# Gated DeltaNet recurrence: the previous tile's mixture is turned ahead of the U products, and taken out with its gate ahead of the solver's step

## The chip, the cores and the metric

One core of a Trainium2 chip runs the whole program in one launch. The metric is device time in microseconds (us), lower is better. The engines are PE (TensorE: matmuls and transposes), DVE (VectorE), ACT (ScalarE), POOL (GpSimd) and SP (SyncE, which issues nearly all transfers here). PEld is PE's weight load, which overlaps with its matmuls.

## What is computed

The reference is one step of a two-layer streaming encoder for 2048 prompt rows and 64 sample rows. Layer 0 (latent attention and mLSTM) is not touched. Layer 1 is a gated DeltaNet, a chunked delta rule with 8 heads of width 128. Cut to its core:

```python
def gdn_chunk(S0, inp):
    q, k, v, g, beta = inp
    G = jnp.cumsum(g, axis=-1)
    decay = jnp.exp(jnp.where(incl, G[..., :, None] - G[..., None, :], -jnp.inf))
    A = beta[..., :, None] * jnp.einsum('bhlk,bhsk->bhls', k, k) * decay * strict
    sol = triangular_solve(A + I, rhs)              # rhs holds beta*v and beta*exp(G)*k
    u = sol[..., :dv] - jnp.einsum('bhlk,bhkv->bhlv', sol[..., dv:], S0)
    o = exp(G)[..., None] * (q @ S0) + ((q @ k.T) * decay) @ u
    S1 = exp(G[..., -1])[..., None, None] * S0 + (k * exp(G[..., -1:] - G)[..., None]).T @ u
    return S1, o
...
    o = rmsnorm(o, g_out) * silu(z)
    return (o @ w_out, ...)          # then x += gate * y, and a last RMSNorm
```

## The kernel before, in words

The program is a row of phases. The last, `recur`, walks over 17 tiles t = 0 to 16, 16 of 128 prompt rows and one (TS) of the 64 sample rows; the state S goes from tile to tile. No scheduler orders it: each engine has its own block of Python code, which is that engine's instruction order, and engines wait for each other on semaphores. PSUM has 8 banks; the table `BANK` gives each product its bank, and `order` lists the fills of all banks so that `count` knows the how-manieth fill of its bank a product is. `claim` on PE waits until the bank's fill before has been read ("freed"); `take` on a reader waits until it is filled.

What each engine does in tile t:

- PE: KS = k S (banks 0, 1), QS = q S (banks 2, 3), U = T R (banks 0, 1), `turn_mix(t-1)` which transposes the mixture of the tile before (mixT, banks 6, 7), dS = ke U (banks 4, 5), AU = a U (banks 2, 3). Then the output projection of tile t-1 (`project`, y0 in bank 6 and y1 in bank 7) in pieces, and between the pieces four short steps that put together the next tile's inverse T from solved 32-blocks: X32 (`couple32`) ahead of y0, T32 and T10 (`join32`) behind y0, X64 (`couple64`) amid y1, T64 (`join64`) behind it. T32 stands in bank 5, as does dS1.
- DVE: R from KS and v (in two halves c = 0, 1), `mean_x(t-2)`, o from QS, in some tiles a step of the solver, `final(t-2)` (the last norm's output row), `turned_mix(t-1)` which takes mixT out of banks 6 and 7 with the gate z, the new S from dS, o += AU, the row lengths (r_ms), `add_y` half 0, the new mixture r_mix, the copy of T32, `add_y` half 1.
- ACT takes out U, X32, T10, X64, T64, and squares o. POOL's `prepare(t+1)` scales the next tile's keys (ke) and values (vb), two multiplies of 128x1024 that start behind `mean_x`; then a power for the row lengths, and the decayed state.
- SP issues the loads of tile t+2 and the store of y(t-2), in one order, behind semaphores.

The solver inverts the 32-blocks of four tiles at a time on DVE, one of its four parts in a tile: parts 0, 1, 2, 3 in tiles 0 to 3, again in tiles 5 to 8, and again in tiles 10 to 13. Tiles 4, 9, 14, 15 and 16 have no part of it. Below, tiles 1 to 3, 5 to 8 and 10 to 13 are the eleven solver tiles (tile 0 has no mixture of a tile before).

PE's helper `products` records every KS, QS, U, dS and AU on one line (L3010); they are told apart by their operands: r_S with k_n_kT is KS, r_S with r_qT QS, r_R U, r_U with k_n_kv dS, r_U with r_aT AU. L3065 is the transpose, L3076 the projection, L3021 X32, L3031 T32, L3036 T10, L3045 X64, L3055 T64.

Of the kernel before, what the change touches and what calls it, by code (L numbers as in the profile page):

```python
# [2822 lines left out]
def recur(nc, io, sc, K):  # L2823


    with ExitStack() as ctx:
# [48 lines left out]
        order = [(n, 0) for n in LEVELS]  # L2875
        for t in range(TILES + 1):
            now, before = t < TILES, t > 0
            order += [(n, t) for n in ("KS0", "KS1", "QS0", "QS1", "U0", "U1") if now]
            order += [(n, t - 1) for n in ("mixT0", "mixT1") if before]
            order += [(n, t) for n in ("dS0", "dS1", "AU0", "AU1") if now]  # L2880
            order += [(n, t - 1) for n in ("y0", "y1") if before]
            order += [(n, t + 1) for n in LEVELS if t + 1 < TILES]
# [123 lines left out]
        def _(pe):  # L3006
            def products(name, t, c, left, right):
                o, filled_ = claim(pe, f"{name}{c}", t)
                for h in range(4 * c, 4 * c + 4):
                    mm = nc.tensor.matmul(o[:, (h - 4 * c) * P:(h - 4 * c + 1) * P], left(h), right(h), start=True, stop=True)  # L3010
                mm.then_inc(filled_, 1)
# [73 lines left out]
            for t in range(TILES):  # L3085
                u, s, got = t % 2, which(t), 16 * (t // 2 + 1)
                if t > 0:
                    pe.wait_ge(kT_in[u], 16 * ((t + 1) // 2))
                for c in GR:
                    state_is(pe, t, c)  # L3090
                    products("KS", t, c, lambda h: kT[u][:, h, :], lambda h: S[s][:, h, :])
                pe.wait_ge(qT_in[u], got)
                for c in GR:
                    products("QS", t, c, lambda h: qT[u][:, h, :], lambda h: S[s][:, h, :])
                used(pe, "T64", t)
                for c in GR:
                    pe.wait_ge(r_ready, 2 * t + c + 1)
                    products("U", t, c, lambda h: TT[u][:, h, :], lambda h: R[:, h, :])
                if t >= 1:
                    turn_mix(t - 1)  # L3100
                pe.wait_ge(ke_ready, t + 1)
                for c in GR:
                    used(pe, f"U{c}", t)
                    products("dS", t, c, lambda h: ke[u][:, h, :], lambda h: U[:, h, :])
                pe.wait_ge(aT_in[u], 2 * got)
                for c in GR:
                    products("AU", t, c, lambda h: aT[u][:, h, :], lambda h: U[:, h, :])

                more = t + 1 < TILES
                if more:  # L3110
                    couple32(t + 1)
                if t >= 1:
                    project(t - 1, 0, 0)
                    project(t - 1, 0, 1)
                if more:
                    join32(t + 1)
                if t >= 1:
                    project(t - 1, 1, 0)
                if more:
                    couple64(t + 1)  # L3120
                if t >= 1:
                    project(t - 1, 1, 1)
                if more:
                    join64(t + 1)
# [120 lines left out]
        @block.vector  # L3245
        def _(dve):
            def add_y(t, half):
                n, u = rows(t), t % 2
                w = slice(half * 512, (half + 1) * 512)
                if half == 0:  # L3250
                    dve.wait_ge(x_in[u], 16 * (t // 2 + 1))
                o, free = take(dve, f"y{half}", t)
                lanes = slice(64, 128) if t == TS and half else slice(0, n)
                nc.vector.tensor_tensor(yg[:n, w], o[lanes, :], gate[:n, which(t), w], ALU.mult).then_inc(free, 1)
                used(dve, f"y{half}", t)
                nc.vector.tensor_tensor(x[u][:n, w], x[u][:n, w], yg[:n, w], ALU.add).then_inc(x2_ready, 1)

            def mean_x(t):
                dve.wait_ge(x2_squared, t + 1)
                nc.vector.tensor_scalar(fs[:, 1:2], fs[:, 0:1], EPS, None, ALU.add).then_inc(x2_mean, 1)  # L3260

            def final(t):
                n = rows(t)
                dve.wait_ge(x2_rstd, t + 1)
                nc.vector.scalar_tensor_tensor(yo[:n, :], x[t % 2][:n, :], fs[:n, 2:3], g_fin[:n, :],  # L3265
                                               ALU.mult, ALU.mult).then_inc(y_ready, 1)

            def join32(t):
                o, free = take(dve, "T32", t)
                for r, q in PAIRS:  # L3270
                    ins = nc.vector.tensor_copy(TT[t % 2][quarter(r), :, quarter(q)], narrow(o)[quarter(r)])
                ins.then_inc(free, 1)

            def turned_mix(t):
                n = rows(t)
                dve.wait_ge(z_in[t % 2], 16 * (t // 2 + 1))
                for c in GR:
                    o, free = take(dve, f"mixT{c}", t)
                    nc.vector.scalar_tensor_tensor(mixT[:, heads(c), :n], view(o)[:, :, :n], g_half[:, 0:1], z[t % 2][:, heads(c), :n],  # L3279
                                                   ALU.mult, ALU.mult).then_inc(free, 1)  # L3280

            nc.vector.tensor_scalar(g_half[:, :], K["cols"][:, 83:84], 0.5, None, ALU.mult).then_inc(g_set, 1)
            dve.wait_ge(g_set, 1)
            solver.begin(dve)
            join32(0)
            for t in range(TILES):
                u, s = t % 2, which(t)
                for c in GR:
                    o, free = take(dve, f"KS{c}", t)
                    if t >= 1:  # L3290
                        done(dve, f"U{c}", t - 1)
                    nc.vector.tensor_tensor(R[:, heads(c), :], view(o), over(sx[:, t, 0, heads(c)]), ALU.mult).then_inc(free, 1)  # L3292
                    used(dve, f"KS{c}", t)
                    dve.wait_ge(vb_ready, t + 1)
                    nc.vector.tensor_tensor(R[:, heads(c), :], vb[u][:, heads(c), :], R[:, heads(c), :],
                                            ALU.subtract).then_inc(r_ready, 1)
                if t >= 2:
                    mean_x(t - 2)
                for c in GR:
                    o, free = take(dve, f"QS{c}", t)  # L3300
                    if t >= 1:
                        dve.wait_ge(mix_ready, t)
                    nc.vector.tensor_tensor(o_sb[:, heads(c), :], view(o), over(sx[:, t, 0, heads(c)]), ALU.mult).then_inc(free, 1)  # L3303
                for k, a in enumerate(FIRST):
                    if a <= t < a + 4:
                        solver.step(dve, k, t - a)
                if t >= 2:
                    final(t - 2)
                if t >= 1:
                    turned_mix(t - 1)  # L3310
                for c in GR:
                    o, free = take(dve, f"dS{c}", t)
                    dve.wait_ge(sd_ready, 2 * t + c + 1)
                    nc.vector.tensor_tensor(S[s][:, heads(c), :], Sd[:, heads(c), :], view(o), ALU.add).then_inc(free, 1)
                for c in GR:
                    o, free = take(dve, f"AU{c}", t)
                    used(dve, f"QS{c}", t)
                    nc.vector.tensor_tensor(o_sb[:, heads(c), :], o_sb[:, heads(c), :], view(o), ALU.add).then_inc(free, 1)
                dve.wait_ge(squared, t + 1)
                nc.vector.scalar_tensor_tensor(ms[:, GH:2 * GH], ms[:, 0:GH], 1.0 / GD, K["eq"][:, t, :],  # L3320
                                               ALU.mult, ALU.add).then_inc(o_mean, 1)
                if t >= 1:
                    add_y(t - 1, 0)
                dve.wait_ge(o_rstd, t + 1)
                nc.vector.tensor_tensor(mix[:, :, :], o_sb[:, :, :], over(ms[:, 2 * GH:]), ALU.mult).then_inc(mix_ready, 1)
                if t + 1 < TILES:
                    join32(t + 1)
                if t >= 1:
                    add_y(t - 1, 1)
            mean_x(TS - 1)  # L3330
            final(TS - 1)
            turned_mix(TS)
            add_y(TS, 0)
            add_y(TS, 1)
            mean_x(TS)
            final(TS)
# [111 lines left out]
```

## Time and profile before

| | us |
|---|---|
| median of 3 runs | 3646.35 |
| lowest, highest | 3644.28, 3647.7 |
| the profiled execution's own time | 3641.62 |
| its span (first to last instruction) | 3640.0 |
| PE busy | 3387.1 (93%) |
| DVE busy | 1841.6 (51%) |
| ACT busy | 1112.9 (31%) |
| POOL busy | 686.9 (19%) |

The profile is of one execution, and its time lies a little below the runs' median. Times inside it are us from the span's start; `recur` runs from about 3036 to the end. A busy PE may still run at the lower of its clock levels: PEclk is the granted TensorE clock as a share of full speed (1.2 and 2.4 GHz are its levels, so 0.5 and 1.0). A row "a <- b" at the end of an instruction gives its engine's idle time ahead of it and what ended that.

### The profile page before, as it was taken

The page shows a single profiled execution, that of the slowest core. Times are in us where ns is not written, and L with a number is a line of the kernel's source. Part 1 is how long each engine was busy: PE and PEld are TensorE (multiplying, and loading weights), DVE is VectorE, ACT ScalarE, POOL GpSimd, SP SyncE. Part 2 cuts the span into 40 slices and gives each one's busy share as a digit, 9 for nine tenths or more (in the row PEclk, how much of TensorE's full clock was granted, in tenths as well). Part 3 has the DMA queues.
Part 4 walks back from the last instruction along what each step waited for, and adds up shares of the span by engine and source line. Part 5 has one row for each costly group of instructions (what it writes and reads, how often), then busy time and mean ns, then how long its engine had stood idle before and what let it go on. Part 6 is the DMA issues. An engine that isn't in the chain of part 4 may idle for free. (4 is left out here: it accounts for less than half of the span.)

```text
span 3640.0 us, 49525 instructions
## 1 busy us (share of the span) xinstructions
PE 3387.1 (93%) x18689; PEld 2333.1 (64%) x18689; DVE 1841.6 (51%) x2970; ACT 1112.9 (31%) x3015; POOL 686.9 (19%) x567
## 2 busy tenths in 40 slices
PE   6999999999989999979996999999999887888888
PEld 3555555555557777755554888877788886555555
DVE  3122222222245555545555867858677384656564
ACT  1121121221135555421112533526324453222221
POOL 0000000000020000000003445444444113222231
PEclk9999999999979999989998999999999977999999
DMA  8521221221254110034322444444445588464542
GB/s 290 169 79 51 81 78 51 81 71 56 71 147 115 27 26 17 11 115 146 115 77 85 142 131 136 139 129 132 113 126 139 164 240 242 116 158 123 145 132 68
DMA packets 422191, 412.61 MB, mean 113 GB/s; under 512 B 133300, under 2 KB 356960, under 8 KB 419808
## 3 DMA queue, kind: packets, MB, share of 16 engines
q1 hardware_dynamic: 374888, 366.78, 34.9%
q10 hardware_dynamic: 40232, 19.55, 2.2%
q0 software_dynamic: 6864, 23.47, 2.2%
q8 instruction: 135, 2.21, 0.3%
q14 instruction: 72, 0.59, 0.1%
HBM read 281.72 MB, written 128.01 MB: 113 GB/s over the span
## 5 line engine op out<-in xcount | busy, mean ns | idle before, releaser
L575 PE MATMUL a_bank<-k_big,a_hT 128*128 128x512 f32 x1024 | 444.9, 592 | 0.0
L2342 DVE SCALAR_TENSOR_TENSOR d_cv<-d_xb,k_wconv,d_cv 128x512 f32<-128x512 f32 (+1 forms) x288 | 386.4, 1355 | 11.5 <-ACT d_cv L2193 3.6
L575 PEld LDWEIGHTS a_bank<-k_big,a_hT 128*128 128x128 f32 x1024 | 192.1, 190 | 229.7 <-issue 229.6
L3076 PE MATMUL r_bank<-k_w_next,r_mixT 128*128 128x512 f32 x512 | 250.6, 641 | 66.0 <-DVE r_mixT L3279 66.0
L1099 PE MATMUL c_ps<-k_big,c_q 96*128 96x512 f32 (+3 forms) x576 | 236.0, 540 | 0.0
L1550 PE MATMUL m_bank<-m_w_out,m_mixT 128*128 128x512 f32 x512 | 222.6, 593 | 0.0
L3076 PEld LDWEIGHTS r_bank<-k_w_next,r_mixT 128*128 128x128 f32 x512 | 101.0, 205 | 180.6 <-issue 111.9
L1226 ACT ACTIVATE c_prob<-c_ps,c_negmax 128x1024 f32<-128x1024 f32 (+7 forms) x200 | 170.3, 856 | 50.4 <-DVE c_negmax L1305 32.1
L1308 DVE TENSOR_REDUCE c_part<-c_ps 128x1 f32<-128x1024 f32 (+8 forms) x136 | 129.1, 972 | 102.1 <-PE c_ps L1099 83.3
L1550 PEld LDWEIGHTS m_bank<-m_w_out,m_mixT 128*128 128x128 f32 x512 | 96.0, 190 | 115.0 <-issue 115.0
L1198 ACT ACTIVATE c_probT<-c_pst 128x512 f32<-128x512 f32 (+3 forms) x166 | 93.2, 561 | 243.5 <-PE c_pst L1112 242.9
L1112 PE MATMUL c_pst<-k_consts,c_prob 128*128 128x128 f32 x1124 | 163.7, 280 | 1.7 <-ACT c_probT L1198 1.0
L1099 PEld LDWEIGHTS c_ps<-k_big,c_q 96*128 96x128 f32 x576 | 102.9, 197 | 90.2 <-issue 76.6
L2026 POOL TENSOR_TENSOR d_sums<-k_big 128x512 f32<-128x512 f32 x64 | 85.0, 1328 | 380.3 <-PE d_bankc L2065 380.2
L535 POOL TENSOR_TENSOR a_xs<-a_xs,k_expo 128x1 f32<-128x1 f32 (+1 forms) x17 | 9.4, 550 | 778.8 <-DVE a_xs L756 778.8
L1133 PE MATMUL c_pso<-c_probT,c_v 128*64 128x128 f32 (+1 forms) x2320 | 154.5, 278 | 0.8 <-DVE c_probT L1193 0.8
L575 PE MATMUL a_bank<-k_a_lat,a_hT 128*128 128x296 f32 (+1 forms) x512 | 152.4, 456 | 2.2 <-ACT a_hT L682 2.2
L1112 PEld LDWEIGHTS c_pst<-k_consts,c_prob 128*128 128x128 f32 x1124 | 129.0, 143 | 14.4 <-issue 10.0
L1133 PEld LDWEIGHTS c_pso<-c_probT,c_v 128*64 128x64 f32 x2320 | 122.3, 138 | 24.2 <-issue 22.5
L1193 DVE COPY c_probT<-c_pst 128x512 f32<-128x512 f32 (+4 forms) x166 | 93.8, 565 | 75.5 <-PE c_pst L1112 74.9
L575 PEld LDWEIGHTS a_bank<-k_a_lat,a_hT 128*128 128x128 f32 x512 | 96.9, 192 | 54.0 <-issue 4.9
L2065 PE MATMUL d_banka<-k_big 128*128 128x256 f32 (+1 forms) x512 | 129.7, 397 | 1.6 <-DVE k_big L1941 1.6
(426 smaller groups left out, 6283.1 us busy)
## 6 DMA issues: line engine op xcount, KB each, us to landing
k_big<-in_c_w_in SPq DMA_DIRECT2D x64, 1024.0 KB, 6.0
k_n_kv<-scratch_qkv SPq DMA_DIRECT2D x17, 1024.0 KB, 5.4
scratch_qkv<-d_ts SPq DMA_DIRECT2D x64, 256.0 KB, 2.3
a_w_ada<-in_c_w_ada SPq DMA_DIRECT2D x16, 768.0 KB
l_kT<-scratch_g_kT SPq DMA_DIRECT2D x17, 512.0 KB, 5.3
l_qT<-scratch_g_qT SPq DMA_DIRECT2D x17, 512.0 KB, 6.0
k_n_kT<-scratch_g_kT SPq DMA_DIRECT2D x17, 512.0 KB, 6.2
r_qT<-scratch_g_qT SPq DMA_DIRECT2D x17, 512.0 KB, 7.5
```

What stands on the lines that cost most here:

```text
L575: mm = nc.tensor.matmul(o[:n, 0:w], hT[u][:, k, :n], weights[:, k, at:at + w], start=(k == 0), stop=(k == KD - 1))
L1099: mm = nc.tensor.matmul(ps[:, o:o + e - a], q[k % 2][0:DQ, h, :], keys_of(DQ, h, a, e), start=True, stop=True)
L1112: mm = nc.tensor.transpose(pst[c % 2][:w, j % 4, :], prob[s % 3][:, j * P:j * P + w], ident)
L1133: mm = nc.tensor.matmul(pso[k % 2][u * DV:(u + 1) * DV, h0 // 2, :n], v[:w, col0[t] // P + j, (h0 + u) * DV:(h0 + u + 1) * DV], probT[both ...
L1193: copy(probT[s % 4][:w, 4 * g:4 * g + m, :], pst[c % 2][:w, 0:m, :]).then_inc(turned_out[c % 2], 1)
L1198: return nc.scalar.activation(out, src, ACT.Copy)
L1226: nc.scalar.activation(prob[s % 3][:, c0:c1], ps[:, o:o + c1 - c0], ACT.Exp, bias=negmax[:, s % 4:s % 4 + 1], accum_out=sums[at(t) % 3][:, ...
L1308: nc.vector.tensor_reduce(part[:, u4, i:i + 1], ps[:, o:o + c1 - c0], AXX, ALU.max).then_inc(part_max, 1)
L1550: mm = nc.tensor.matmul(o[:n, :], mixT[:, k, :n], w_out[:, k, half * 512:(half + 1) * 512], start=(k == 0), stop=(k == KD - 1))
L2065: mm = nc.tensor.matmul(o[:, 0:n], left[:, k, :], hT[round_of(i) % 2][:, slot, k, 0:n], start=opens and k == 0, stop=k == 3, skip_group_ch ...
L2342: ins = nc.vector.scalar_tensor_tensor(cv[e][:, 0:w], m[:, j:j + w], K["wconv"][:, j * NB + b:j * NB + b + 1], cv[e][:, 0:w], ALU.mult, AL ...
L3076: mm = nc.tensor.matmul(o[:n, :], mixT[:, k, :n], w_out[:, k, half * 512:(half + 1) * 512], start=(k == 0), stop=(k == KD - 1))
```

## The change

Two calls move, and one pair of entries in the table of fills moves with them. On PE `turn_mix(t-1)` goes from behind the U products to ahead of them. On DVE `turned_mix(t-1)` goes from behind the solver's step and `final` to ahead of both. Nothing is added and nothing is taken away. mixT and y alone use banks 6 and 7, U does not, so that every bank still has its fills in the order that it had.

```diff
@@ recur: the order of the fills
-            order += [(n, t) for n in ("KS0", "KS1", "QS0", "QS1", "U0", "U1") if now]
+            order += [(n, t) for n in ("KS0", "KS1", "QS0", "QS1") if now]
             order += [(n, t - 1) for n in ("mixT0", "mixT1") if before]
+            order += [(n, t) for n in ("U0", "U1") if now]
             order += [(n, t) for n in ("dS0", "dS1", "AU0", "AU1") if now]
@@ PE
                     products("QS", t, c, lambda h: qT[u][:, h, :], lambda h: S[s][:, h, :])
+                if t >= 1:
+                    turn_mix(t - 1)
                 used(pe, "T64", t)
                 for c in GR:
                     pe.wait_ge(r_ready, 2 * t + c + 1)
                     products("U", t, c, lambda h: TT[u][:, h, :], lambda h: R[:, h, :])
-                if t >= 1:
-                    turn_mix(t - 1)
                 pe.wait_ge(ke_ready, t + 1)
@@ DVE
                     nc.vector.tensor_tensor(o_sb[:, heads(c), :], view(o), over(sx[:, t, 0, heads(c)]), ALU.mult).then_inc(free, 1)
+                if t >= 1:
+                    turned_mix(t - 1)
                 for k, a in enumerate(FIRST):
                     if a <= t < a + 4:
                         solver.step(dve, k, t - a)
                 if t >= 2:
                     final(t - 2)
-                if t >= 1:
-                    turned_mix(t - 1)
                 for c in GR:
                     o, free = take(dve, f"dS{c}", t)
```

PE's order in tile 2 before, from KS to the second projection; r_mix is the mixture of tile 1, mixT what its transpose becomes:

```order
L3010 MATMUL r_bank<-r_S,k_n_kT 128x128 x8
L3010 MATMUL r_bank<-r_S,r_qT 128x128 x8
L3010 MATMUL r_bank<-r_R,k_n_TT 128x128 x8
L3065 MATMUL r_bank<-k_consts,r_mix 128x128 x8
L3010 MATMUL r_bank<-r_U,k_n_kv 128x128 x8
L3010 MATMUL r_bank<-r_U,r_aT 128x128 x8
L3021 MATMUL r_bank<-k_n_Tc,k_n_nA 32x32 x16
L3076 MATMUL r_bank<-k_w_next,r_mixT 128x512 x8
L3031 MATMUL r_bank<-k_n_TT,r_Xe 32x32 x16
```

The same place with the change (its line numbers are one higher):

```order
L3011 MATMUL r_bank<-r_S,k_n_kT 128x128 x8
L3011 MATMUL r_bank<-r_S,r_qT 128x128 x8
L3066 MATMUL r_bank<-k_consts,r_mix 128x128 x8
L3011 MATMUL r_bank<-r_R,k_n_TT 128x128 x8
L3011 MATMUL r_bank<-r_U,k_n_kv 128x128 x8
L3011 MATMUL r_bank<-r_U,r_aT 128x128 x8
L3022 MATMUL r_bank<-k_n_Tc,k_n_nA 32x32 x16
L3077 MATMUL r_bank<-k_w_next,r_mixT 128x512 x8
L3032 MATMUL r_bank<-k_n_TT,r_Xe 32x32 x16
```

The eight transposes now stand between QS and U, and dS follows U directly.

DVE's order in tile 2 before, from o to the sum with AU; r_prod and r_Xd are the solver's product and its sums (part 2 of the solver), r_yo is `final`:

```order
L3303 TENSOR_TENSOR r_o<-r_bank,k_sx 128x512 x2
L2483 TENSOR_TENSOR r_prod<-r_B,r_T 128x2048
L2485 TENSOR_REDUCE r_Xd<-r_prod 128x16x8
L2483 TENSOR_TENSOR r_prod<-r_B,r_T 128x1024
L2485 TENSOR_REDUCE r_Xd<-r_prod 128x16x8
L3265 SCALAR_TENSOR_TENSOR r_yo<-r_x,r_fs,k_g_fin 128x1024
L3279 SCALAR_TENSOR_TENSOR r_mixT<-r_bank,r_g_half,r_z 128x512 x2
L3314 TENSOR_TENSOR r_S<-r_Sd,r_bank 128x512 x2
L3318 TENSOR_TENSOR r_o<-r_o,r_bank 128x512 x2
```

The same place with the change:

```order
L3304 TENSOR_TENSOR r_o<-r_bank,k_sx 128x512 x2
L3280 SCALAR_TENSOR_TENSOR r_mixT<-r_bank,r_g_half,r_z 128x512 x2
L2483 TENSOR_TENSOR r_prod<-r_B,r_T 128x2048
L2485 TENSOR_REDUCE r_Xd<-r_prod 128x16x8
L2483 TENSOR_TENSOR r_prod<-r_B,r_T 128x1024
L2485 TENSOR_REDUCE r_Xd<-r_prod 128x16x8
L3266 SCALAR_TENSOR_TENSOR r_yo<-r_x,r_fs,k_g_fin 128x1024
L3315 TENSOR_TENSOR r_S<-r_Sd,r_bank 128x512 x2
L3319 TENSOR_TENSOR r_o<-r_o,r_bank 128x512 x2
```

The two gated reads of mixT now come ahead of the four solver instructions and `final`; S and the sum with AU keep their place behind all of it.

## Rows read from the trace of the kernel before

**Rows 1.** Waits of PE in `recur`: us in total, times, longest.
```profile
PE r_bank L3076 <- DVE r_mixT L3279: 66.0, 11, 7.4
```
**Rows 2.** Solver tiles 1, 2, 6, sum of eleven: length, busy PE, PEld, DVE, ACT, POOL, PEclk.
```profile
3069.42:3102.11 32.69, 30.22 (x233) 21.35 (x232) 19.61 (x28) 5.95 (x23) 5.48 (x4) 0.96 0.51 127
3102.11:3139.75 37.64, 30.35 (x234) 20.64 (x233) 24.04 (x27) 6.99 (x25) 11.42 (x6) 0.91 0.45 123
...
3242.11:3279.15 37.04, 30.89 (x235) 20.88 (x233) 22.76 (x31) 6.99 (x25) 8.74 (x6) 0.91 0.48 125
...
sum 404.85, PE 338.84 PEld 229.82 DVE 249.76 ACT 75.80 POOL 101.96; mean PE 30.80 PEld 20.89 DVE 22.71 ACT 6.89 POOL 9.27
```
**Rows 3.** The same view of a plain tile (tile 9; 4, 14 and 15 alike).
```profile
3354.78:3383.71 28.93, 28.93 (x235) 20.10 (x233) 14.85 (x23) 8.90 (x26) 8.90 (x6) 1.00 0.68 183
```
**Rows 4.** Timeline of PE, tile 2: KS and X32 (start us, us, what).
```profile
3102.11 2.05 PE L3010 MATMUL r_bank<-r_S,k_n_kT 128*128 128x128 f32 x16
...
3112.11 1.09 PE L3021 MATMUL r_bank<-k_n_Tc,k_n_nA 32*32 32x32 f32 x32
```
**Rows 5.** Timeline of PE, the projection's first half in tiles 1 and 2 (idle before).
```profile
3084.24 7.11 PE L3076 MATMUL r_bank<-k_w_next,r_mixT 128*128 128x512 f32 x16 [2.47 <-DVE r_mixT L3279]
...
3120.50 8.49 PE L3076 MATMUL r_bank<-k_w_next,r_mixT 128*128 128x512 f32 x16 [7.29 <-DVE r_mixT L3279]
```
**Rows 6.** Chain of waits through tile 9: y0, T32, T64 (start us, us, what).
```profile
3365.88 7.06 PE r_bank L3076 x16
3372.94 0.93 PE r_bank L3031 x29
...
3382.71 1.07 PE r_bank L3055 x16
```
**Rows 7.** Timeline of PE, tile 0, where no transpose stands between U and dS.
```profile
3052.53 1.95 PE L3010 MATMUL r_bank<-r_R,k_n_TT 128*128 128x128 f32 x16
3054.32 2.02 PE L3010 MATMUL r_bank<-r_U,k_n_kv 128*128 128x128 f32 x16
```
**Rows 8.** Timeline of DVE, tile 2.
```profile
3106.03 1.28 DVE L3303 TENSOR_TENSOR r_o<-r_bank,k_sx 128x512 f32<-128x512 f32 x2
3107.23 4.98 DVE L2483 TENSOR_TENSOR r_prod<-r_B,r_T 128x2048 f32<-128x2048 f32 x1
...
3118.95 1.40 DVE L3279 SCALAR_TENSOR_TENSOR r_mixT<-r_bank,r_g_half,r_z 128x512 f32<-128x512 f32 x2
3120.27 1.27 DVE L3314 TENSOR_TENSOR r_S<-r_Sd,r_bank 128x512 f32<-128x512 f32 x2
```
**Rows 9.** Timeline of POOL, tile 2: the two multiplies of `prepare`.
```profile
3106.71 1.90 POOL L3216 TENSOR_TENSOR k_n_kv<-k_n_kv,r_wk 128x1024 f32<-128x1024 f32 x1
3108.57 5.41 POOL L3217 TENSOR_TENSOR k_n_kv<-k_n_kv,k_nk 128x1024 f32<-128x1024 f32 x1
```
**Rows 10.** Timeline of DVE, tile 4: the gated reads.
```profile
3186.60 1.40 DVE L3279 SCALAR_TENSOR_TENSOR r_mixT<-r_bank,r_g_half,r_z 128x512 f32<-128x512 f32 x2
```
**Rows 11.** Timeline of POOL, tile 4: `prepare`, second multiply.
```profile
3185.55 2.89 POOL L3217 TENSOR_TENSOR k_n_kv<-k_n_kv,k_nk 128x1024 f32<-128x1024 f32 x1
```
**Rows 12.** Timeline of DVE, the new S in tiles 3 and 6.
```profile
3158.02 1.28 DVE L3314 TENSOR_TENSOR r_S<-r_Sd,r_bank 128x512 f32<-128x512 f32 x2
...
3259.12 1.28 DVE L3314 TENSOR_TENSOR r_S<-r_Sd,r_bank 128x512 f32<-128x512 f32 x2
```
**Rows 13.** Timeline of DVE: new S and copies of T32 in tile 0, `add_y` in tile 1.
```profile
3057.58 1.29 DVE L3314 TENSOR_TENSOR r_S<-r_Sd,r_bank 128x512 f32<-128x512 f32 x2
...
3066.56 0.84 DVE L3271 COPY k_n_TT<-r_bank 32x256 f32<-32x256 f32 x2
...
3092.18 1.32 DVE L3256 TENSOR_TENSOR r_x<-r_x,r_yg 128x512 f32<-128x512 f32 x1
```
**Rows 14.** Timeline of SP, tile 7: the last loads of the inverse's blocks.
```profile
3303.97 4.23 SPq L2534 DMA_DIRECT2D k_n_Tc<-scratch_g_T  x3
```
**Rows 15.** All loads of these blocks, by their tile (k_n_Tc).
```profile
DMA to landing us min/median/max: 2.1/4.0/6.8
```

## The prediction

> **What bounds the kernel now.** The page names PE as the busiest engine, but a share over the whole span says nothing of `recur`. I read PE's waits there first: one line holds nearly all of them, 66.0 us in 11 waits of the projection's first half y0 for DVE's gated read of mixT [rows 1]. Busy time by tile then shows where: the eleven solver tiles take 404.85 us together at a granted clock near 0.91 [rows 2], while a plain tile takes 28.93 us, all of it PE busy, at 1.00 [rows 3]. So in a plain tile PE is the bound, and in a solver tile PE stands before y0 until DVE has done the solver's part. The timeline gives the price of one such stand: in tile 2 PE is idle for 7.29 us, and then y0 takes 8.49 us [rows 5] instead of the 7.06 of a plain tile [rows 6]. A solver tile's excess is thus idle time plus the slower clock that follows it. Eleven plain tiles would take 11 x 28.93 = 318.2, 86.6 less than the solver tiles do: 66.0 of it are the waits, and most of the other 20.6 is matmuls at the lower level of the clock.
>
> **The change part by part.** I count in each tile from the start of its KS (3102.11 in tile 2 [rows 4]).
>
> *What goes.* The gated reads no longer stand behind the solver. The o products start at 3106.03 and the next instruction at 3107.23 [rows 8]; the reads, 1.32 from their start to that of the next (3118.95 to 3120.27), would start at 3107.23, and mixT is free for PE at about 6.4 us into the tile. PE reaches y0 at 3120.50 - 7.29 = 3113.21 [rows 5], 11.1 into it. The whole wait goes, with a cover of 4.7 us.
>
> *The transposes on PE.* The same eight, ahead of U instead of behind it. In their old place they hid ACT's evacuation of U, which dS waits for. Tile 0 shows what dS costs without that cover, since it has no transpose: dS starts 1.79 behind U, as any such product does, and takes 2.02 for its neighbour's 1.95 [rows 7]. I take 0.07 a tile, in 16 tiles. Nothing in the transposes' new place is late: R's second half, which U's second half waits for, is ready about when QS ends, and their input r_mix was made in the tile before. If evacuation were not quick, the bound is one evacuation, 0.6 a tile.
>
> *What is late next.* With its wait gone PE comes to T32 at 11.10 + 0.07 + 7.06 = 18.23 into the tile [rows 5, 6]. T32 goes into bank 5, which dS1 leaves when DVE has written the new S, and S still stands behind the solver. Now S ends at 3120.27 + 1.27, that is at 19.43 in tile 2 [rows 8], at 19.55 in tile 3 (whose KS starts at 3139.75, where tile 2 ends [rows 2]), and at 18.29 in tile 6 [rows 2, 12]. Parts 0 take DVE less time than part 1. So a new wait of a little over 1 us is waiting in tiles with parts 2 and 3, six of them (2, 3, 7, 8, 12, 13), if S stays where it is.
>
> *Does S stay there?* DVE does the same work ahead of S in another order, but POOL stands beside it. In tile 2 the solver's first product starts at 3107.23 and ends at 3112.21 [rows 8]; POOL's first multiply ends at 3108.61, and the second, which takes 1.90 as the first did when undisturbed, lasts 5.41 [rows 9]. So the product stood until POOL's first multiply was over, ran 3.60, and POOL's second stood for it. The gated reads are not held up by POOL: in tile 4 they take 1.40 in the middle of its second multiply [rows 10, 11]. With the change the product therefore comes 1.32 later, at 3108.55, and POOL's second multiply starts at 3108.57. If POOL goes first, the product starts behind it at about 3110.46 and ends 1.85 later than before; S moves by 1.85 - 1.32 = +0.53, and PE waits 19.96 - 18.23 = 1.73 in tile 2 and 1.85 in tile 3. If the product goes first, it ends at about 3112.2 as before, S comes 1.32 earlier, at 18.11 and 18.23, and PE waits for nothing. Two starts 0.02 us apart decide nothing on paper; I take POOL first (1.8 in each of the six), since a product that has just come has still to begin its read, and keep both ends.
>
> The Trainium skill ("SBUF — State Buffer", section "Who interferes with whom") says that DVE and GpSimd share a port pair as an exclusive lock for a whole instruction, that a DVE instruction with two SBUF inputs meets a GpSimd instruction that reads SBUF, and that one with a single SBUF input does not. The trace agrees: the product has two such inputs and stood, the gated read has one and did not. By that rule the sum is that of either order above, 3573 or 3562; were 4.98 the product's plain duration, S would not move, PE would wait 1.2 to 1.3, and the sum would be about 3570.
>
> In tiles 6 and 11 the two orders put S between 16.97 and 18.82, so PE waits 0 to 0.6; I take 0.
>
> *The rest of a tile.* From T32 to T64 PE needs 9.77 [rows 6]. T64 waits for DVE's copies of T32, which in tile 0 end 8.53 behind S (3058.87 to 3067.40 [rows 13]), and in later tiles have one half of `add_y` ahead of them, whose last sum took 1.32 beside POOL in tile 1 [rows 13]. Most of it falls into a wait for POOL's power that tile 0 has too; if 0.7 stays outside, it is 9.2, a cover of 0.5. SP's loads hang on `final`, 1.85 later in the tile with POOL first. In tile 7 the last block load is issued by 3308.20 [rows 14], 29.05 in, so 30.9, and the slowest landed in 6.8 [rows 15]: 37.7. X32 of the next tile needs it at 30.8 + 10.1 = 40.9. Covered by 3.2.
>
> *The sum.* A plain tile becomes 29.00. Tile 1: 32.69 - 2.47 + 0.07 = 30.29 [rows 2, 5]; its S is early enough, part 1 with POOL idle. Tiles 5, 6, 10, 11: 29.00 each, 116.0. The six: 6 x 30.8 = 184.8. Together 331.1 against 404.85, a gain of 73.8. Tiles 4, 9, 14, 15, 16 lose 5 x 0.07 = 0.35. The gain is 73.4 us. The profiled execution took 3641.62, its span 3640.0 with 1.6 outside: 3568.2 for such an execution. The median of the runs is 4.7 above it, so the forecast is 3646.35 - 73.4 = **3573**.
>
> **The rivals.**
>
> *The product goes first, no wait at T32.* The six tiles fall to 29.0 as well: 10.8 more, 3562. For it speaks that by the starts alone it is 0.02 ahead; against it that so small a lead may be lost in how each engine begins.
>
> *POOL first, and the clock falls in the new waits.* After 7.29 idle y0 took 1.43 too long; after 2.47 idle in tile 1 it took 7.11, next to nothing [rows 5]. The new waits are 1.8. If each still costs the 1.43: 6 x 1.43 = 8.6, 3582.
>
> *The loads come late.* Tiles are 7 us shorter and bring the same bytes; the DMA share is 0.45 to 0.51 in solver tiles but 0.68 in a plain one [rows 2, 3], which PE did not feel. If landing took twice the slowest seen, X32 would wait 13.6 - 10.0 = 3.6 in the six tiles: 3595.
>
> *The wait only moves.* T32's bank could keep PE for as long as mixT did. That needs S at about 25 us into tile 2 (18.23 + 6.8), 5 us later than POOL can make it; then 3646, no change.
>
> *Slower.* PE becomes busy without a pause over some 476 us (331 and five plain tiles of 29). If the granted clock did not hold at that load, every matmul of the stage stretches: at a mean of 476 / (476 + 73) = 0.87 the gain is gone, at 0.75 the stage takes 635, and the kernel about 3731. Against it: plain tiles hold 1.00 with PE busy all through [rows 3], 14 and 15 one behind the other.
>
> **How the numbers follow.** Forecast (POOL first, clock stays) 0.45; product first 0.30; slow clock in the new waits 0.12; late loads 0.06; only moved 0.03; slower 0.03; something else that is still faster 0.01. The range from 3559 to 3588 holds the first three with a few us of spread on either side (the bounds 0.6 a tile for dS and for tiles 6 and 11 lie within it) and leaves out the others, 0.13. About 0.2% (7 us) is what a measurement can tell from no change here. Faster is everything but two rivals: 0.94; same 0.03; slower 0.03.
>
> **What the changed profile would show.** PE's waits for mixT at y0 gone in `recur` (but for the last tile's own); a wait of T32 (L3032 there) for DVE's r_S in tiles 2, 3, 7, 8, 12, 13 of 1.5 to 2 us, or none if the product went first; y0 at 7.06 everywhere; plain tiles at 29.00; solver tiles 29.0 to 30.9; POOL's second multiply at its plain 1.9 if POOL went first, 5.4 in tile 2 if not. The prediction is wrong if T32 waits longer than 3 us, if X32 waits for a load, if T64 waits for the copies of T32, or if tiles 14 and 15 grow by more than 0.2.

## The result and the profile after

The changed kernel took 3559.1 us (median of 4 runs, 3555.96 to 3560.95) against 3647.02 beside it: a ratio of 0.9758, 95% interval 0.9741 to 0.9775. On the 3646.35 shown before that is 3558, 15 below the forecast of 3573, and just outside the range's lower end, 3559. Faster was right; the gain is some 88 us by the runs and 82.1 by the two profiled executions (spans 3640.0 and 3557.9), where 73 were forecast.

Busy time by tile of the changed kernel, where [rows 2] stood before: solver tiles 1, 2 and 6 with the sum of all eleven, and one plain tile, 9. The columns are the stretch, its length, then busy us (and instructions) of PE, PEld, DVE, ACT and POOL, the granted clock, DMA share and GB/s.

```profile
3070.40:3101.27 30.87, 30.87 (x233) 21.98 (x232) 19.98 (x28) 5.95 (x23) 6.47 (x4) 0.94 0.54 137
3101.27:3130.42 29.15, 29.14 (x235) 20.17 (x233) 23.70 (x27) 6.99 (x25) 12.49 (x6) 1.00 0.50 139
...
3217.75:3246.81 29.06, 29.06 (x235) 20.17 (x233) 22.38 (x31) 6.99 (x25) 9.80 (x6) 1.00 0.56 149
...
sum 322.09, PE 321.84 PEld 223.65 DVE 246.29 ACT 75.88 POOL 113.34; mean PE 29.26 PEld 20.33 DVE 22.39 ACT 6.90 POOL 10.30
```
```profile
3305.18:3334.24 29.06, 29.06 (x235) 20.16 (x233) 13.92 (x23) 8.91 (x26) 9.04 (x6) 1.00 0.81 222
```

The eleven solver tiles lost 404.85 - 322.09 = 82.8 us, all that the span lost and a little more; a plain tile grew from 28.93 [rows 3] to 29.06. From tile 2 to tile 15 every tile is now PE's own work at full clock, with at most 0.09 us idle in one. PE's waits in `recur` say the same: the 66.0 us for the gated read [rows 1] are gone, and among what is left (the start of the phase, its last tile) no wait stands for r_S.

```profile
PE r_bank L3132 <- DVE r_mixT L3280: 4.5, 1, 4.5
PE r_bank L3056 <- DVE k_n_TT L3272: 3.7, 1, 3.7
PE r_bank L3046 <- ACT k_n_Tc L3161: 1.9, 2, 1.4
PE r_bank L3032 <- ACT r_Xe L3156: 1.8, 2, 0.9
```

The timeline of PE in tile 2, from KS to T32, beside [rows 4, 5]:

```profile
3101.27 2.05 PE L3011 MATMUL r_bank<-r_S,k_n_kT 128*128 128x128 f32 x16
...
3104.95 1.04 PE L3066 MATMUL r_bank<-k_consts,r_mix 128*128 128x128 f32 x8
3105.82 1.95 PE L3011 MATMUL r_bank<-r_R,k_n_TT 128*128 128x128 f32 x16
3107.67 2.02 PE L3011 MATMUL r_bank<-r_U,k_n_kv 128*128 128x128 f32 x16
3109.53 1.95 PE L3011 MATMUL r_bank<-r_U,r_aT 128*128 128x128 f32 x16
...
3112.43 7.13 PE L3077 MATMUL r_bank<-k_w_next,r_mixT 128*128 128x512 f32 x16
3119.58 1.00 PE L3032 MATMUL r_bank<-k_n_TT,r_Xe 32*32 32x32 f32 x29
```

The transposes (L3066) stand ahead of U; y0 (L3077) follows X32 with no idle time and takes 7.13 instead of 8.49, and T32 (L3032) starts 18.31 into the tile; the forecast had PE there at 18.23. Between U and AU there are 3.71 us where two products take 3.58: the 0.13 by which a plain tile grew.

What decided the rest is on DVE and POOL. Their timelines in tile 2, beside [rows 8, 9]:

```profile
3106.39 1.40 DVE L3280 SCALAR_TENSOR_TENSOR r_mixT<-r_bank,r_g_half,r_z 128x512 f32<-128x512 f32 x2
3107.71 3.75 DVE L2483 TENSOR_TENSOR r_prod<-r_B,r_T 128x2048 f32<-128x2048 f32 x1
...
3118.25 1.28 DVE L3315 TENSOR_TENSOR r_S<-r_Sd,r_bank 128x512 f32<-128x512 f32 x2
```
```profile
3105.87 1.91 POOL L3217 TENSOR_TENSOR k_n_kv<-k_n_kv,r_wk 128x1024 f32<-128x1024 f32 x1
3107.73 5.49 POOL L3218 TENSOR_TENSOR k_n_kv<-k_n_kv,k_nk 128x1024 f32<-128x1024 f32 x1
```

The product started 0.02 us ahead of POOL's second multiply and took 3.75, its plain time; the multiply took 5.49 for its plain 1.9, so it was POOL that stood. S ends at 3119.53, 18.26 into the tile instead of 19.43, and PE waits for next to nothing. The prediction had 18.11 for this order, with 3.66 left for the product (3108.55 to 3112.21). This is the rival "the product goes first", by the margin that the prediction had worked out.

### The profile page after: what moved, and what is told of

It reads as the page before. It is cut to its first block and busy times, and to the rows that moved or that the text cites. A ratio compares the mean times of both kernels' runs of the same rounds, so it can differ in the third digit from the quotient of the medians.

```text
span 3557.9 us, 49525 instructions
## 1 busy us (share of the span) xinstructions
PE 3368.0 (95%) x18689; PEld 2324.2 (65%) x18689; DVE 1840.0 (52%) x2970; ACT 1114.0 (31%) x3015; POOL 698.2 (20%) x567
## 5 line engine op out<-in xcount | busy, mean ns | idle before, releaser
L3077 PE MATMUL r_bank<-k_w_next,r_mixT 128*128 128x512 f32 x512 | 231.9, 601 | 0.0
L3077 PEld LDWEIGHTS r_bank<-k_w_next,r_mixT 128*128 128x128 f32 x512 | 93.5, 190 | 102.7 <-issue 100.5
L1112 PEld LDWEIGHTS c_pst<-k_consts,c_prob 128*128 128x128 f32 x1124 | 129.1, 143 | 14.4 <-issue 10.0
```

What stands on the lines that cost most here:

```text
L1112: mm = nc.tensor.transpose(pst[c % 2][:w, j % 4, :], prob[s % 3][:, j * P:j * P + w], ident)
L3077: mm = nc.tensor.matmul(o[:n, :], mixT[:, k, :n], w_out[:, k, half * 512:(half + 1) * 512], start=(k == 0), stop=(k == KD - 1))
```

## The experiments

Two theories stood after the result. **The port**: the early gated read gives the gain, and its last 11 us hang on whether the solver's first product or POOL's second multiply starts first. **The rival**: that order is an accident without weight; the transposes' early place, or simply the shorter way to y0, gives all of the gain. A first set of four was run on one chip, a second on another, each beside the kernel before. For the readings the ten solver tiles 2, 3, 5 to 8 and 10 to 13 are summed, since tile 1 carries the phase's start: 372.2 before (404.85 - 32.69), 291.2 in the changed kernel (322.09 - 30.87).

**e1: the transposes alone.** The changed kernel with DVE's gated read back in its old place.

```diff
-                if t >= 1:
-                    turned_mix(t - 1)
                 for k, a in enumerate(FIRST):
                     if a <= t < a + 4:
                         solver.step(dve, k, t - a)
                 if t >= 2:
                     final(t - 2)
+                if t >= 1:
+                    turned_mix(t - 1)
```

> Only the transposes on PE stand ahead of U; DVE's gated read stays behind the solver. Theory (the gain is all DVE's, the transposes' new place costs 0.13 a tile because dS no longer has cover for ACT's evacuation of U): 16 x 0.13 = 2.1 us slower than before, ratio 1.0006, PE still waits 66 us in 11 times for the gated read. Rival (the transposes' place is what frees PE): ratio 0.976.

Ratio 1.0001 (0.9992 to 1.0011). PE's wait for the gated read is still there, and tile 4 takes what plain tiles take in the changed kernel:

```profile
PE r_bank L3077 <- DVE r_mixT L3280: 64.3, 11, 7.3
```
```profile
3180.99:3210.05 29.06, 29.06 (x234) 20.17 (x232) 14.84 (x23) 8.91 (x26) 8.90 (x6) 1.00 0.72 195
```

The transposes' place gives nothing by itself and costs the 0.13 a tile; 2 us over the kernel is less than these runs can tell.

**e2: the gated read alone.** The kernel before, with `turned_mix(t - 1)` ahead of the solver's step on DVE and `turn_mix(t - 1)` still behind U on PE.

> Only DVE's gated read stands ahead of the solver; the transposes stay behind U, so that DVE stands about 0.9 us for them and the solver's first product comes about 0.9 us later than in the changed kernel, behind the start of POOL's second multiply. Theory (who has the shared port first decides): POOL's second multiply takes its plain 1.9 in tile 2, the product ends 1.8 later, S too, PE waits about 1.8 for S ahead of T32 in tiles 2, 3, 7, 8, 12, 13, plain tiles 28.93: about 8 us slower than the changed kernel, ratio 0.978. Rival (the transposes' move is worth nothing, port or not): solver tiles 29.0 to 29.8 and ratio 0.975 to 0.976.

Ratio 0.9807 (0.9793 to 0.9820). Tile 2 on DVE and POOL, and PE's wait ahead of T32:

```profile
3105.86 1.41 DVE L3279 SCALAR_TENSOR_TENSOR r_mixT<-r_bank,r_g_half,r_z 128x512 f32<-128x512 f32 x2 [0.97 <-PE r_bank L3065]
3107.18 4.44 DVE L2483 TENSOR_TENSOR r_prod<-r_B,r_T 128x2048 f32<-128x2048 f32 x1
```
```profile
3106.15 1.90 POOL L3217 TENSOR_TENSOR k_n_kv<-k_n_kv,k_nk 128x1024 f32<-128x1024 f32 x1
```
```profile
PE r_bank L3031 <- DVE r_S L3314: 10.7, 6, 1.9
```

DVE stood 0.97 for the transposes, came behind the start of POOL's multiply, and PE got the six waits that the forecast had put into the changed kernel. The ten tiles take 305.4, 14 more than in the changed kernel: more than the 8 expected, because in three of them the clock fell as well (see e3). So most of the gain is the read's, and the transposes' move is what lets it come in time for the port.

**e3 and e4: a delay of two sizes.** The changed kernel with one sum on DVE that nothing reads, between the gated read and the solver's part; each of the two kernels has one of the two sums. The sum has one input, and POOL does not hold it up: the short one takes 0.24 us beside POOL's multiply in e3 and 0.24 without it in e7.

```diff
                 if t >= 1:
                     turned_mix(t - 1)
+                    if any(a <= t < a + 4 for a in FIRST):
+                        nc.vector.tensor_reduce(pad[:, t:t + 1], K["wconv"][:, :], AXX, ALU.add)     # e3
+                        nc.vector.tensor_reduce(pad[:, t:t + 1], w_out[:, 0, :], AXX, ALU.add)       # e4
```

> The changed kernel with one short sum of 96 elements (about 0.15 us) on DVE between the gated read and the solver's part in the eleven solver tiles. Theory (POOL's second multiply gets the port, for all of its 1.9 us): the first product ends 1.8 later, PE waits 1.7 to 1.9 for S ahead of T32 in six tiles, about 10 us slower than the changed kernel, ratio 0.9787; if PE's clock falls in those waits, 8 us more. Rival (0.15 us costs 0.15 us): at most 1 us, ratio 0.976.

> The same with a sum of 1024 elements (about 1.2 us) in that place. Theory: the product waits for the end of POOL's second multiply as with the short sum, so the eightfold delay costs the same, about 10 us, ratio 0.9787, PE's six waits again 1.7 to 1.9. Rival (the delay counts as it is): six waits of 1.2 to 1.3, about 7 us, ratio 0.9777, and the short sum costs an eighth of it.

Ratios 0.9799 (0.9785 to 0.9812) and 0.9810 (0.9795 to 0.9826). Tile 2 of e3, DVE and POOL, and then of e4:

```profile
3106.50 0.24 DVE L3309 TENSOR_REDUCE r_pad<-k_wconv 128x1 f32<-128x96 f32 x1
3106.66 5.33 DVE L2483 TENSOR_TENSOR r_prod<-r_B,r_T 128x2048 f32<-128x2048 f32 x1
```
```profile
3106.52 1.90 POOL L3219 TENSOR_TENSOR k_n_kv<-k_n_kv,k_nk 128x1024 f32<-128x1024 f32 x1
```
```profile
3109.58 1.21 DVE L3309 TENSOR_REDUCE r_pad<-k_w_next 128x1 f32<-128x1024 f32 x1
3110.71 4.37 DVE L2483 TENSOR_TENSOR r_prod<-r_B,r_T 128x2048 f32<-128x2048 f32 x1
```

The short sum moved the product by 0.16 us, from 0.02 ahead of POOL's multiply to 0.14 behind it, and its end by 1.7: it now runs behind the whole multiply, which is back at 1.90. The long sum moved the start by 1.13 and the end hardly further, since the product merely stands for less of that time (4.37): in e3 and in e4 it ends 3.57 and 3.58 behind the end of POOL's second multiply (3106.52 and 3109.60, each 1.90 long). PE's waits for r_S, six in each:

```profile
PE r_bank L3033 <- DVE r_S L3318: 9.8, 6, 1.8
```
```profile
PE r_bank L3033 <- DVE r_S L3318: 9.9, 6, 1.8
```

The ten tiles take 305.6 and 305.8: seven times the delay for the same price, as when the product waits for one event, the end of POOL's multiply, and not as when a delay counts by its length. That price is 14.4 us for 0.16 us of work a tile, where 10 were expected, or 8 more than that if the clock fell in all six waits. Tiles 1, 2 and 3 of e3 and the sum of all eleven show why:

```profile
3068.68:3100.07 31.39, 31.39 (x234) 22.50 (x233) 20.27 (x29) 5.95 (x23) 6.46 (x4) 0.92 0.56 137
3100.07:3132.59 32.52, 30.76 (x234) 20.87 (x232) 25.43 (x28) 6.99 (x25) 8.90 (x6) 0.95 0.49 136
3132.59:3163.26 30.67, 29.13 (x235) 20.17 (x233) 25.26 (x28) 6.99 (x25) 8.90 (x6) 1.00 0.51 140
...
sum 337.02, PE 327.25 PEld 226.40 DVE 258.54 ACT 75.82 POOL 95.47; mean PE 29.75 PEld 20.58 DVE 23.50 ACT 6.89 POOL 8.68
```

Tile 2 has a pause of 1.76 (its length less PE's busy time) and a granted clock of 0.95, and grew by 3.4; tile 3 pauses for 1.54 at 1.00 and grew by 1.5. Tiles 7 and 12 read like tile 2, tiles 8 and 13 like tile 3, in e2, e3 and e4 alike. In tile 2 of e3 the granted clock was 1.00 up to the pause and through T32 behind it, and 0.50, the lower level, from 3122 to 3124; the first half of y1 (L3078) took 5.25 there and 3.70 in tile 3:

```profile
3120.12 1.00 PE L3033 MATMUL r_bank<-k_n_TT,r_Xe 32*32 32x32 f32 x29 [1.76 <-DVE r_S L3318]
...
3121.64 5.25 PE L3078 MATMUL r_bank<-k_w_next,r_mixT 128*128 128x512 f32 x8
...
3153.85 3.70 PE L3078 MATMUL r_bank<-k_w_next,r_mixT 128*128 128x512 f32 x8
```

**e5 to e7: POOL out of the way.** e5 is the changed kernel again. In e6 `mean_x`, which starts POOL's multiplies, stands behind the solver's part, and `final` behind the new S and the sum with AU; e7 is e6 with the short sum of e3.

```diff
-                if t >= 2:
-                    mean_x(t - 2)
                 for c in GR:
                     o, free = take(dve, f"QS{c}", t)
...
                         solver.step(dve, k, t - a)
                 if t >= 2:
-                    final(t - 2)
+                    mean_x(t - 2)
...
                     nc.vector.tensor_tensor(o_sb[:, heads(c), :], o_sb[:, heads(c), :], view(o), ALU.add).then_inc(free, 1)
+                if t >= 2:
+                    final(t - 2)
                 dve.wait_ge(squared, t + 1)
```

> The changed kernel as it is, beside the next three on the same chip: ratio 0.976 as before, every solver tile between 29.0 and 29.3.

> The changed kernel with mean_x (which starts POOL's multiplies) behind the solver's part, and final behind the new S and the sum with AU. No solver product meets POOL. Theory (S ahead of T32 is all that PE needs): S ends about 17 us into tiles 2 and 3, no wait at T32, all tiles 29.06, 0.6 us faster than the changed kernel, ratio 0.9756. Rival (later loads): SP's block loads are issued 2 us later and X32 waits for them, a microsecond or more in several tiles, ratio 0.977 or more.

> That kernel with the short sum of 96 elements between the gated read and the solver, which cost 13 us in the changed kernel. Theory (it cost POOL's place at the port and nothing else): here it costs nothing, no wait at T32, ratio as without it, 0.9756. Rival (the sum itself, or the place where it stands, costs): ratio 0.979 to 0.980, six waits at T32.

Ratios 0.9767 (0.9754 to 0.9780), 0.9759 (0.9746 to 0.9773) and 0.9759 (0.9746 to 0.9772). The ten tiles take 291.2, 290.6 and 290.6. Tile 1 lies outside what e5 expected of every solver tile, at 30.37; it is the tile that the sums leave out, and it took between 30.0 and 31.7 in e2 to e8. Tile 1 and the sum of all eleven in e7, then tile 2 on DVE and POOL:

```profile
3065.48:3095.86 30.38, 30.38 (x234) 21.49 (x233) 19.95 (x29) 5.95 (x23) 6.47 (x4) 0.95 0.56 138
...
sum 320.96, PE 320.96 PEld 223.15 DVE 245.64 ACT 75.84 POOL 102.51; mean PE 29.18 PEld 20.29 DVE 22.33 ACT 6.89 POOL 9.32
```

```profile
3102.23 0.24 DVE L3307 TENSOR_REDUCE r_pad<-k_wconv 128x1 f32<-128x96 f32 x1
3102.39 3.75 DVE L2483 TENSOR_TENSOR r_prod<-r_B,r_T 128x2048 f32<-128x2048 f32 x1
...
3111.79 1.28 DVE L3316 TENSOR_TENSOR r_S<-r_Sd,r_bank 128x512 f32<-128x512 f32 x2
```
```profile
3112.46 1.90 POOL L3218 TENSOR_TENSOR k_n_kv<-k_n_kv,r_wk 128x1024 f32<-128x1024 f32 x1
```

The same sum in the same place costs 14.4 us when POOL's multiply stands beside it, and nothing when POOL comes behind the new S. Two things moved in e6 and e7, though, and `final` behind S brings S forward by itself: S ends 17.21 into tile 2 of e7, 1.0 us before PE wants T32, so that the small delay alone would be covered there. What shows POOL's part is the product's own time behind the same sum, 3.75 here and 5.33 in e3; what `mean_x` is worth without `final` was not run. X32 waits for no load in e6 or e7, though `final` and the loads behind it come later.

**e8: the same with the transposes in their old place.** e6 with `turn_mix(t - 1)` behind U again.

> The same late mean_x and final without the sum, and with the transposes in their old place behind U. Theory: DVE stands 0.97 us for mixT and the solver's product starts later, but POOL is not there to take its place; S ends close to 18.1 us into tiles 2 and 3, when PE wants T32, so waits of at most 0.2; plain tiles 28.93 because U's evacuation is covered again: 2 to 2.7 us faster than the changed kernel, ratio 0.9751. Rival (the read's lateness costs as with the early mean_x): six waits of 1.6 to 1.9, ratio 0.980.

Ratio 0.9755 (0.9742 to 0.9768). Tiles 2 and 3:

```profile
3098.70:3127.74 29.04, 29.00 (x235) 20.09 (x233) 23.99 (x27) 6.99 (x25) 9.91 (x6) 1.00 0.37 123
3127.74:3156.66 28.92, 28.92 (x234) 20.09 (x232) 23.80 (x27) 6.99 (x25) 9.89 (x6) 1.00 0.58 161
```

The ten tiles take 289.6, 1.7 less than in the changed kernel, and its plain tiles 28.92. DVE stands 1.03 for the transposes, as in e2, and it costs some 0.1 in tiles 2, 7 and 12 and nothing in the others: POOL is not there to take the product's place (it takes 3.71), and `final`, 1.28, no longer stands ahead of S, which ends 18.15 into tile 2, just as PE wants T32:

```profile
3115.57 1.28 DVE L3312 TENSOR_TENSOR r_S<-r_Sd,r_bank 128x512 f32<-128x512 f32 x2
```

How the credit divides between the two moves was not run. By the ten tiles this is the shortest version, and it does not hang on which of two starts comes first. By the whole span (3551.9 to 3554.5 in e5 to e8) and by the runs none of the four can be told from the changed kernel.

## Why the prediction came out as it did

*What bounds the kernel.* Right. The wait for the gated read was the excess of the solver tiles, together with the slower clock behind it: 82.8 us went, of the 86.6 between the solver tiles and plain ones.

*What goes.* Right: y0 starts without a wait in all eleven, at the 7.13 that the timeline gives it in a plain tile. The prediction's 7.06 is of the chain, where each piece ends at the next one's start; its price of the slower clock, 8.49 - 7.06 = 1.43, compares the two views and is 1.36 within the timeline.

*The transposes.* Right in kind, a little small: 0.13 a tile instead of 0.07. In tile 0 only one half of dS was late; in the other tiles both halves are (U to dS 1.85 for 1.79, and dS 2.02). e1 and e8 show it to be the transposes' place.

*What is late next.* Right: S is what T32 waits for, as soon as S is late; e2, e3 and e4 made the six waits appear in the six tiles named.

*Does S stay there?* Here the prediction failed. It had worked out that the two starts lie 0.02 apart, said that this decides nothing on paper, and then took "POOL first", on the thought that a product that has just come has still to begin its read. In all six tiles the product went first, at a lead of 0.02 to 0.03 us. The term 6 x 1.8 = 10.8 us was thus not there, and the sum by the other order was 3562. That is still 3 above the 3559.1 that the runs gave, and 4 above the 3558 that it makes on the runs shown before: 4.7 had been added for the distance of the median from the profiled execution, and the changed kernel's own profiled execution, 3559.48, lies on its median. In the executions' own terms the sum for this order, 3641.62 - 84.2 = 3557.4, was 2.1 too low: 0.6 from tile 1 (30.87 for 30.29), 0.9 from the 0.06 by which the transposes' place was put too low in each tile, and 0.6 from the six tiles, which took 29.08 to 29.22 since S is a little later than this order had it.

*The rivals.* "The clock falls in the new waits" could not show in the changed kernel, but e3 shows that it was half right: in three of six such tiles it does, for 1.6 each. Had POOL gone first, the kernel would have been about where e3 is, 3572. The forecast of 3573 left that term out, and would have met the number by luck, because 4.7 too many stood beside it. Late loads, a moved wait and a slower clock all through: none showed, though the DMA share of the solver tiles rose from 0.45 to 0.53 before to 0.50 to 0.59. The one wait of T64 for T32's copies (3.7) is in tile 0, where it was before.

*The range.* It ended at 3559 on the fast side, 3 below a rival that was given 0.30; with the spread of the runs (5 us) and the offset that need not carry over, that side had too little room.

## What to carry to other kernels

A step moved out of one wait moves everything behind it against the other engines: work out which starts land within some tens of nanoseconds of each other, and put both orders into the range at full weight. Where a gain hangs on such an order, moving the other engine's trigger (here one tiny instruction, together with `final`) can settle it, here at no cost, and frees the order of the rest. A delay that costs the same at two sizes points to a lost place in a queue; the held-up instruction's own duration then shows which.

## What the runs showed of the hardware

- A solver product, 3.6 to 3.75 us by itself, and POOL's multiplies exclude each other whole: whichever is second waits to the end of the first (5.49 for 1.9 on POOL, 5.33 for 3.75 on DVE). The Trainium skill ("SBUF — State Buffer", section "Who interferes with whom") says that the port pair of the two engines is an exclusive lock, and the trace agrees. At leads of 0.02 to 0.03 us the recorded start does not tell who wins. In the plain tiles of the changed kernel `final` meets the same multiply. In tile 4 it starts 0.02 ahead and stands, where the solver's product in tile 2 went first by as much; in tile 9 it starts 0.03 ahead and goes first:

```profile
3166.06 3.00 DVE L3266 SCALAR_TENSOR_TENSOR r_yo<-r_x,r_fs,k_g_fin 128x1024 f32<-128x1024 f32 x1
...
3311.61 1.28 DVE L3266 SCALAR_TENSOR_TENSOR r_yo<-r_x,r_fs,k_g_fin 128x1024 f32<-128x1024 f32 x1
```
```profile
3166.08 1.90 POOL L3218 TENSOR_TENSOR k_n_kv<-k_n_kv,k_nk 128x1024 f32<-128x1024 f32 x1
...
3311.64 3.01 POOL L3218 TENSOR_TENSOR k_n_kv<-k_n_kv,k_nk 128x1024 f32<-128x1024 f32 x1
```

- A pause of 1.71 to 1.90 us in an otherwise full PE was followed by a granted clock of 0.95 in tiles 2, 7 and 12 of e2, e3 and e4; one of 1.47 to 1.70 in tiles 3, 8 and 13 left it at 1.00. The two ranges nearly touch. Whether the length decides or what stands around the pause was not tried and stays open.
